# Four squares of the prompt's gates on GpSimd instead of ScalarE

### What is the reference?

```python
def rglru_direction(xc, h0, w_a, b_a, w_x, b_x, lam, reverse):
    r = jax.nn.sigmoid(einsum(xc, w_a) + b_a)
    i = jax.nn.sigmoid(einsum(xc, w_x) + b_x)
    log_a = -LRU_C * r * jax.nn.softplus(-lam)
    a = jnp.exp(log_a)
    b = jnp.sqrt(-jnp.expm1(2.0 * log_a)) * (i * xc)      # sqrt(1 - a*a) * (i * xc)
    ...
    _, h = lax.associative_scan(_lin_combine, (a, b), axis=1, reverse=reverse)   # h = a*h + b

def layer(x, mod, h0_fwd, h0_bwd, p, grid):
    ...                                   # norm, input projection, conv, RG-LRU in two directions,
    x = x + g1 * o                        # token MLP, output projection
    h = rms_norm(x, p["norm2"]) * (1 + sc2) + sh2
    x = x + g2 * conv_ffn(h, p, grid)     # up-projection, conv of width 3, silu(g) * val, down-projection
```

### Which lines change?

The squares `a*a` of the prompt's first two blocks (four of 128x512, f32) are issued by GpSimd in its side work at count 25 and no longer by ScalarE at its count 26. ScalarE's four roots wait for GpSimd's semaphore instead of its own. The other two blocks stay as they are.

```diff
@@ pool_program, side work
         def prompt():
+            yield from side.until(25)
+            for i in range(4):
+                c, d = i // 2, i % 2
+                pool.wait_ge(*a_lru.at(("p", c, d, "a")))
+                pool.tensor_tensor(out=ls_p[i][:, 1, :], in0=ls_p[i][:, 0, :], in1=ls_p[i][:, 0, :], op=ALU.mult).then_inc(
+                    *g_asq.up(("p", c, d)))
             for c in range(2):
                 yield from side.until(27 + c)
                 for d in range(2):
@@ ScalarE's program, side work
                 yield
-                for i in range(4):
+                for i in range(4 if pair == 1 else 0):
                     c, d = 2 * pair + i // 2, i % 2
                     act.wait_ge(*a_lru.at(("p", c, d, "a")))
                     act.activation(out=ls_p[i][:, 1, :], in_=ls_p[i][:, 0, :], func=AF.Square).then_inc(*a_asq.up(("p", c, d)))
                 yield
                 for i in range(4):
                     c, d = 2 * pair + i // 2, i % 2
-                    act.wait_ge(*a_asq.at(("p", c, d)))
+                    act.wait_ge(*(a_asq if pair == 1 else g_asq).at(("p", c, d)))
                     act.activation(out=ls_p[i][:, 1, :], in_=ls_p[i][:, 1, :], func=AF.Sqrt, bias=quart[:], scale=-0.25).then_inc(
                         *a_sqrt.up(("p", c, d)))
```

More of the change, by code:

```diff
@@ L251, in _build @@
         "dve_nb", "dve_tap", "dve_fin", "dve_nst")]
-    v_cast, a_cast, a_asq, v_asq, v_st, v_b, g_b, g_hid, g_fin, a_fin, s_hid, g_shid = [sig(n) for n in (
-        "dve_cast", "act_cast", "act_asq", "dve_asq", "dve_st", "dve_b", "pool_b", "pool_hid", "pool_fin", "act_fin", "dve_shid", "pool_shid")]
+    v_cast, a_cast, a_asq, v_asq, v_st, v_b, g_b, g_hid, g_fin, a_fin, s_hid, g_shid, g_asq = [sig(n) for n in (
+        "dve_cast", "act_cast", "act_asq", "dve_asq", "dve_st", "dve_b", "pool_b", "pool_hid", "pool_fin", "act_fin", "dve_shid", "pool_shid", "pool_asq")]
     def hsig(t, k):
```

### What does the profiler show before the change?

How to read it: one execution, slowest core, us unless ns; L and a number is a source line. 1 busy time by engine, 2 the same in 40 slices (tenths; PEclk the granted TensorE clock), 3 DMA queues, 4 the chain that set the end, 5 groups by cost and what they waited for, 6 DMA issues and landing times.

```text
span 721.2 us, 9537 instructions; the slowest of 8 cores (715.8 to 721.2 us)
## 1 busy us (share of the span) xinstructions
PE 612.8 (85%) x3100; PEld 276.7 (38%) x3100; DVE 470.8 (65%) x547; ACT 408.8 (57%) x507; POOL 149.5 (21%) x181
## 2 busy tenths in 40 slices
PE   0456796978669889899977999999999999999993
PEld 0122242446324334344433444446444443444441
DVE  1256989799894569778979889810243357789213
ACT  1447689978843688655784646541123477766311
POOL 2001000110100001313133200311011028875202
PEclk9857897989569999999999999999999999999997
DMA  8997822694991534963434465999439566999913
GB/s 180 232 215 183 123 42 37 112 153 76 218 286 34 88 58 71 159 93 59 61 57 58 70 92 105 178 169 160 77 59 140 95 117 93 212 208 163 166 36 116
DMA packets 23334, 87.45 MB, mean 121 GB/s; under 512 B 2805, under 2 KB 3061, under 8 KB 22264
## 3 DMA queue, kind: packets, MB, share of 16 engines
q0 software_dynamic: 18720, 63.58, 56.6%
q1 hardware_dynamic: 4568, 23.27, 10.2%
HBM read 144.11 MB, written 6.30 MB: 209 GB/s over the span
## 4 chain that ended last, share of the span: by engine, by line
PE 52%; DVE 18%; ACT 12%; issue 10%; DMA 7%; DVEq 1%; POOL 0%; ACTq 0%; POOLq 0%
PE psum_all L744 14%; PE psum_all L793 11%; DMA sb_wring<-wada 6%; PE psum_all L889 5%; DVE ft_p L1654 3%; PE psum_all L509 3%; PE psum_all L875 3%; PE psum_all L677 3%; PE psum_all L731 2%; PE psum_all L558 2%; DVE ft_p L1657 2%; PE psum_all L852 2%; PE psum_all L543 2%; DVE ft L1593 2%; ACT ft L1204 1%
## 5 line engine op out<-in xcount | busy, mean ns | idle before, releaser
L744 PE MATMUL psum_all<-h,sb_wring 128*128 128x512 bf16 x768 | 173.2, 383 | 10.5 <-DVE ft L1596 6.4
L744 PEld LDWEIGHTS psum_all<-h,sb_wring 128*128 128x128 bf16 x768 | 74.7, 98 | 104.9 <-issue 20.1
L1204 ACT ACTIVATE ft<-psum_all,sb_pp 128x1024 f32<-128x1024 f32 x48 | 57.3, 1199 | 46.3 <-PE psum_all L744 46.2
L1593 DVE SCALAR_TENSOR_TENSOR ft<-psum_all,sb_pp,ft 128x1008 f32<-128x1008 f32 x48 | 60.6, 1262 | 24.4 <-ACT ft L1204 24.2
L1596 DVE SCALAR_TENSOR_TENSOR ft<-psum_all,sb_pp,ft 128x1008 f32<-128x1008 f32 x48 | 60.9, 1268 | 5.0
L793 PE MATMUL psum_all<-hid,sb_wring 128*128 128x512 bf16 x264 | 60.2, 385 | 0.9 <-DVE hid L1583 0.9
L1654 DVE SCALAR_TENSOR_TENSOR ft_p<-psum_all,sb_pp,ft_p 128x510 f32<-128x510 f32 x48 | 35.7, 744 | 16.5 <-ACT ft_p L1265 16.5
L358 POOL DMA_DIRECT2D sb_wring<-wup x36 | 20.0, 557 | 118.8 <-PE psum_all L677 51.3
L875 PE MATMUL psum_all<-h_p,sb_wring 128*128 128x512 bf16 x192 | 42.6, 379 | 1.4 <-DVE ft_p L1657 1.4
L875 PE MATMUL psum_all<-h_p,wring 128*128 128x512 bf16 x192 | 42.2, 379 | 1.2 <-DVE ft_p L1657 1.2
L1606 DVE SCALAR_TENSOR_TENSOR xres<-psum_all,sb_modT,xres 128x1024 f32<-128x1024 f32 x8 | 10.3, 1282 | 48.0 <-PE psum_all L793 48.0
(11 more groups left out here) (195 smaller groups left out, 1057.2 us busy)
## 6 DMA issues: line engine op xcount, KB each, us to landing
sb_wring<-wup POOLq DMA_DIRECT2D x36, 512.0 KB, 8.2
sb_wring<-wada POOLq DMA_DIRECT2D x24, 512.0 KB, 13.2
x<-xs SPq DMA_DIRECT2D x4, 2048.0 KB, 18.3
sb_wring<-wdn POOLq DMA_DIRECT2D x20, 384.0 KB, 12.8
sb_wring<-win POOLq DMA_DIRECT2D x13, 512.0 KB, 9.4
wring<-wup POOLq DMA_DIRECT2D x12, 512.0 KB, 10.4
wring<-wdn POOLq DMA_DIRECT2D x12, 384.0 KB, 15.2
xres<-xs SPq DMA_DIRECT2D x4, 1024.0 KB, 17.1
```

The lines of the kernel that those rows point to most:

```text
L744: ins = pe.matmul(ps[:, b + t, :], lhsT=wcol(s, k, h), rhs=h2[:, k, cols(t)], start=k == 0, stop=k == 7)
L1204: act.activation(out=ft[:, o, h, :], in_=wide(b), func=AF.Identity, bias=pp[:, pcols("fb", fc)], scale=pp[:, pcols("fw", 48 + fc)]).then_i ...
L1593: dve.scalar_tensor_tensor(out=sv[:, :, 1:64], in0=pv[:, :, 0:63], scalar=pp[:, pcols("fw", fc)], in1=sv[:, :, 1:64], op0=ALU.mult, op1=AL ...
```

### How long did it take before?

| | |
|---|---|
| time before, median of 3 runs (range) | 723.36 us (721.64 to 780.37) |
| time of the profiled execution | 722.93 us |
| its span on the slowest core (cores 715.8 to 721.2) | 721.2 us |
| PE busy | 612.8 us (85%) |
| DVE busy | 470.8 us (65%) |
| ACT busy | 408.8 us (57%) |
| POOL busy | 149.5 us (21%) |
| chain that ended last, by engine | PE 52%, DVE 18%, ACT 12%, issue 10%, DMA 7% |

### Faster or slower?

Run time stayed within half a per cent, down by 0.27%.

The changed kernel takes 720.77 us (median of 16 runs, 719.03 to 722.32) against 722.98 us before (median of 17 runs). The ratio is 0.9973, 95% interval 0.9963 to 0.9984: 1.95 us saved of 722.98, with an interval of about 1.2 to 2.7 us. The medians, 2.21 us apart, are over all runs; the ratios leave out the slow runs, such as the 780.37 us before, in which the cores of a die were granted a lower clock. A profiled execution of the changed kernel has a span of 719.0 us on its slowest core, core 0 (before: 721.2 us, core 3); ACT is busy for 407.0 us (before 408.8), POOL for 153.6 us (before 149.5).

The account below looks back on a forecast made before the run. The prediction took ScalarE to pace the sample's up-projection from about 354 to 375 us. From about 722.7 us before it took off about 1.9 us and gave 720.9 us, range 719.0 to 723.3.

Parts of the forecast that it names:

- ScalarE paces the stretch: Sample's up-projection, about 354 to 375 us: ScalarE sets the pace, with the prompt's gate work slotted between its evictions.
- the next eviction comes 2.08 us earlier: Eviction at 366.08 us starts only when ScalarE's four squares end; taking them off ScalarE frees 2.08 us.
- 1.7 to 2.1 us of it arrive: Evictions, roots, GpSimd products and VectorE scans move forward by 2.08 us, less up to 0.4 us on VectorE.
- The forecast's own sum: Whole kernel: fast executions before near 722.7 us, a gain of about 1.9 us or 0.26%, given as 720.9 us.
- GpSimd's time: Four squares on GpSimd: about 5.1 to 5.9 us, starting about 359.6 after two weight loads, ending 364.7 to 365.5.
- The roots didn't wait for them: ScalarE's first root would start at 366.5 us, after an eviction and a table load, with no wait for GpSimd's squares.
- GpSimd's second weight load: The second load at the squares' place is held some 5 us, but was issued several tiles ahead.
- up to 0.4 us: Deduction from the 2.08 us where VectorE is busy with two prompt inputs at 364.40 to 365.68 us.
- TensorE is busy throughout behind the stretch, so the gain is kept: Behind the stretch TensorE is busy 42.00 of 42.00 us from 402 to 444, keeping about 1.9 us.

### Why was the prediction right, and what it missed?

The main cause: four squares, 2.08 us in all, were taken off ScalarE, which paced the sample's up-projection there, as they stood ahead of one of its evictions (the copy of a half tile out of PSUM). Leaving these squares out on every engine shortened the stretch from the first gate exponential to the fourth pair of scans from 35.08 to 33.00 us, exactly these 2.08 us; putting them on GpSimd as the change does gives 33.17 us; and doing them on GpSimd and on ScalarE as well gives 35.06 to 35.09 us again, as before. The whole kernel went from 722.98 to 720.77 us in the medians; the ratio, 0.9973 (0.9963 to 0.9984), gives 1.95 us.

- The place and the size were right. The prediction said that ScalarE paces the stretch, that the next eviction comes 2.08 us earlier, that 1.7 to 2.1 us of it arrive, and that the time is 720.9 us. Measured: the eviction 2.08 us earlier, the stretch 1.91 us shorter on all eight cores, 720.77 us. (The forecast's own sum, 722.7 less 1.9, gives 720.8.)
- ScalarE paces only the kernel before. In the changed kernel VectorE does: it was busy for 31.07 of 31.82 us up to the fourth pair of scans and waited for nobody. That ScalarE's path without the squares (33.00 us) and VectorE's path with its standing (33.17 us) come out so close is luck as far as the forecast goes, which had not followed VectorE's path.
- GpSimd's time was mis-sized. By its product of two different tiles, 1.27 us at the least and 1.46 us in the median, four squares were to take 5.1 to 5.9 us, behind both weight loads. They took 4.03 us, 1.03 to 1.05 us each, and began between the two loads. The roots didn't wait for them, as forecast.
- GpSimd's second weight load, which came behind the squares, was issued 5.31 us after the first exponential (at 365.05 us) instead of about 1.3 us, so it was held for about 4 us where 5 were forecast, and no engine waited for weights in the stretch, as forecast.
- What the prediction missed is the price on VectorE. It allowed up to 0.4 us because VectorE would still be at the second two of its prompt inputs when the eviction came, and gave no price to GpSimd and VectorE working at once. In fact one operation of the first two inputs stood for the whole time of GpSimd's four squares, 4.58 us instead of 0.68 us, and TensorE's wait for the tile behind it grew to 3.81 us. That cost only 0.17 us in the end. With the squares left out on both engines, VectorE still waited for ScalarE's evictions three times in this stretch, 2.8 us in all, and its product of the halves and its first pair of scans took 1.62 and 2.58 us; with the change it didn't wait, and these took 1.22 and 2.29 us, the product no longer beside GpSimd's. That makes up for 3.5 of the 3.90 us. Little room was left: with the squares done twice on GpSimd, VectorE stood 8.57 us, the slack was gone, the stretch grew by 3.98 us on five of the eight cores, and the kernel took 725.26 us, 0.32% more than the kernel before.
- "TensorE is busy throughout behind the stretch, so the gain is kept" held on six cores of the profiled execution. On two cores 1.7 us were given back there, in an unbroken run of matmuls that took 46.74 us instead of 45.05 us; over 10 us of it the mean granted clock was 0.86 on one of them where another core had 1.00. Why is not shown. A full busy row says that nothing waits; it doesn't say at which clock.
- Moving VectorE's two inputs behind the squares did away with the collision there, but the scans then started just behind two other GpSimd products and their first pair took 3.26 us instead of 2.29 us. The stretch was 33.67 to 33.70 us, 0.5 us longer than with the change alone; the whole kernel's ratio, 0.9991 (0.9966 to 1.0016), is open.

The Trainium skill, page "SBUF — State Buffer", section "Who interferes with whom", says that a VectorE instruction with two SBUF inputs contends with a GpSimd instruction that reads SBUF, and one with at most one SBUF input doesn't, outside VectorE's two-port modes. The traces agree: the input operation, two SBUF operands, took 4.58 us beside GpSimd's squares, while the taps, with one operand in PSUM, stayed at 1.27 us beside GpSimd's 2.36 us product.

### What carries over to other kernels?

Moving work off the pacing engine is worth what it took there, as long as the receiving engine's time and what it holds up elsewhere fit into waits that already exist; look for those waits (here VectorE's 4.5 us for ScalarE before the change, of which 2.8 us were left without the squares) before the sum is made. When GpSimd is the receiver, list what VectorE does in the same microseconds: an operation that reads two SBUF tiles can stand until a whole run of GpSimd instructions is through, as one did here for 4.58 us. And compare such small gains by one stretch on all cores, counted from a common event: the stretch agreed within 0.02 us on all cores of either kernel, where the whole time of the changed kernel spread over 3.3 us.

### What did the runs show of the hardware that was not expected?

- VectorE didn't get in between GpSimd's back-to-back squares: one operation of 0.68 us waited through four of them (4.58 us) and through eight (8.57 us). It isn't always so: in the kernel before, VectorE's product of the halves was done, in 1.92 us instead of 1.22 us, 1.1 us ahead of the end of a pair of GpSimd products that had started before it. What makes the difference wasn't tried.
- GpSimd's product of a tile with itself (128x512, f32) took 1.03 to 1.05 us; that of two different tiles of the same shape took at least 1.25 us in the same kernels.
- The same work on cores that run the same program can take different times with the granted clock: after 7.79 us of standing, 64 matmuls took 16.91 us on a core that was granted 0.82 and 15.32 us on one that was granted 0.91, means over 17 us.
